# A hybrid decoder layer: expert bias as one product of 96 stacked rows, a buffer of its own for the last store, four loads for the first expert rows, and a new order on VectorE

**Trace summary.** How to read it: one execution, slowest core, us unless ns; L and a number is a source line. 1 busy time by engine, 2 the same in 40 slices (tenths; PEclk the granted TensorE clock), 3 DMA queues, 4 the chain that set the end, 5 groups by cost and what they waited for, 6 DMA issues and landing times. The chain is left out here.

```text
span 1492.5 us, 21068 instructions
## 1 busy us (share of the span) xinstructions
PE 1431.0 (96%) x6853; PEld 1168.5 (78%) x6853; DVE 1240.5 (83%) x1059; ACT 1039.8 (70%) x978; POOL 206.0 (14%) x270
## 2 busy tenths in 40 slices
PE   5989996899999999999999999999999999999996
PEld 5768774688888888888888888888888888888674
DVE  4337846799999899999999999899999999998976
ACT  5468613577777777777777777777777777777654
POOL 6000014301111111111111111111111111110000
PEclk9999997899999999999999999999999999999998
DMA  9023423799999999999999999999999999998631
GB/s 329 26 68 104 169 86 150 295 414 398 377 381 369 377 377 371 385 380 362 379 375 369 370 376 374 368 371 381 371 380 374 373 375 378 375 377 291 237 132 43
DMA packets 109048, 465.88 MB, mean 312 GB/s; under 512 B 19434, under 2 KB 25074, under 8 KB 76250
## 3 DMA queue, kind: packets, MB, share of 16 engines
q1 hardware_dynamic: 93482, 445.24, 78.3%
q0 software_dynamic: 14912, 18.94, 3.6%
q10 hardware_dynamic: 624, 1.31, 0.3%
HBM read 457.50 MB, written 24.96 MB: 323 GB/s over the span
## 5 line engine op out<-in xcount | busy, mean ns | idle before, releaser
L1653 DVE TENSOR_TENSOR pair_lo<-w_slot,pair_hi 128x2048 fp32r<-128x2048 f32 x384 | 870.8, 2290 | 99.8 <-ACT pair_hi L1186 99.8
L1186 ACT ACTIVATE pair_hi<-w_slot 128x2048 fp32r<-128x2048 f32 x384 | 737.4, 1922 | 238.1 <-PE bank L2315 168.5
L2312 PE MATMUL bank<-pair_hi,xg_hi 128*128 128x512 f32 x1024 | 279.9, 396 | 1.8 <-issue 1.8
L2312 PE MATMUL bank<-pair_hi,xg_lo 128*128 128x512 f32 x1024 | 275.4, 391 | 0.0
L2315 PE MATMUL bank<-pair_lo,xg_hi 128*128 128x512 f32 x1024 | 274.9, 391 | 0.0
L2312 PEld LDWEIGHTS bank<-pair_hi,xg_hi 128*128 128x128 f32 x1024 | 191.3, 189 | 47.9 <-issue 10.0
L2312 PEld LDWEIGHTS bank<-pair_hi,xg_lo 128*128 128x128 f32 x1024 | 193.5, 189 | 40.8
L2315 PEld LDWEIGHTS bank<-pair_lo,xg_hi 128*128 128x128 f32 x1024 | 192.9, 188 | 40.0
L2333 PE MATMUL bank<-pair_hi,aT_hi 128*128 128x512 f32 x496 | 135.8, 396 | 0.0
L2338 PE MATMUL bank<-pair_lo,aT_hi 128*128 128x512 f32 x496 | 133.0, 390 | 0.0
L2333 PE MATMUL bank<-pair_hi,aT_lo 128*128 128x512 f32 x496 | 132.9, 390 | 0.0
(11 more groups left out here) (350 smaller groups left out, 1459.2 us busy)
## 6 DMA issues: line engine op xcount, KB each, us to landing
w_slot<-in_w_gu SPq DMA_DIRECT2D x256, 1024.0 KB, 7.0
w_slot<-in_w_dn SPq DMA_DIRECT2D x128, 1024.0 KB, 7.1
raw<-in_w_in SPq DMA_DIRECT2D x3, 2048.0 KB, 22.6
y_in<-expert_rows SPq DMA_DIRECT2D x3, 2048.0 KB, 10.8
raw<-in_w_o SPq DMA_DIRECT2D x2, 2048.0 KB, 8.9
raw<-in_w_ple_gate SPq DMA_DIRECT2D x2, 2048.0 KB, 12.4
uq<-in_x_prompt SPq DMA_DIRECT2D x4, 512.0 KB, 8.1
x_rows<-in_x_prompt SPq DMA_DIRECT2D x4, 512.0 KB, 5.2
```

Of the source, the lines that this page charges most:

```text
L1186: nc.scalar.activation(pair_hi[pair(b, k)][:], w_slot[k + down][:], ACT.Copy).then_inc(hi_ready, 1)
L1653: mine(nc.vector.tensor_tensor(pair_lo[pair(b, k)][:], w_slot[k + down][:], pair_hi[pair(b, k)][:].bitcast(F32), ALU.subtract), lo_ready)
L2312: nc.tensor.matmul(bank[:, n, :], x[:, c, :], w_hi[:, n * CB:(n + 1) * CB], start=False, stop=False)
```

**Old kernel.**

| | before |
|---|---|
| time, median of 3 | 1495.93 us (1495.89 to 1500.62) |
| span of the profiled execution | 1492.5 us |
| TensorE (PE) busy | 1431.0 us (96%) |
| VectorE (DVE) busy | 1240.5 us (83%) |
| ScalarE (ACT) busy | 1039.8 us (70%) |
| stretch 1398 to 1418 | PE 20.00, DVE 19.68, ACT 8.85 of 20 us |
| stretch 1418 to 1430 | PE 11.78, DVE 7.96, ACT 5.99 of 12 us |
| stretch 1430 to 1470 | PE 40.00, DVE 30.95, ACT 23.17 of 40 us |
| stretch 1470 to 1492.5 | PE 8.88, DVE 10.74, ACT 10.48 of 22.5 us |

**Computes.**

```python
h = h + mix                                   # gated MLP and attention, not touched here
logits = rmsnorm(h, g_moe) @ w_router + b_router
top_val, top_idx = lax.top_k(logits, 4)       # 4 of 32 experts
gates = softmax(top_val)
# each token, for each of its experts e:
#   y_e = clamped_swiglu(x @ w_gu[e] + b_gu[e]) @ w_dn[e] + b_dn[e]
h = h + sum_e(gates_e * y_e)
gate = sigmoid(rmsnorm(h, g_ple) @ w_ple_gate)
h = h + gate * (ple @ w_ple_proj)             # 256 -> 1024
y = rmsnorm(h, g_final)
```

**Change tried.** Five things are done, all at the end of the kernel. The biases of the experts are loaded three times, one under another (96 rows), and split: rows 0 to 63 keep the high part, rows 64 to 95 the low part. The turned gates are stacked high, low, high in the same way, so that one pair of fp32r matmuls over 96 rows gives the three partial products that belong together. The last block's rows are copied to `y_last` (the space of `xg`) and stored from there, with the indices loaded ahead. The first tile's expert rows come in four loads and not in two. VectorE's list is put in another order. The bias products of the last two tiles move on TensorE behind the first gate product of tile 0, the one of the last tile into another pair of banks.

```diff
--- before.py
+++ after.py
@@ -618,20 +618,23 @@
     wp_lo = at("wp_lo", [P, PC, D], F32R, RAW + 4 * HALF_B)
     wp_hi = at("wp_hi", [P, PC, D], F32R, UP)
     ple_in = at("ple_in", [P, NT, PLE], F32, RAW + 5 * HALF_B)
-    b_down = at("b_down", [E, D], F32, RAW + 5 * HALF_B + NT * PLE * 4)
+    b_down = at("b_down", [3 * E, D], F32, RAW + 5 * HALF_B + NT * PLE * 4)
     gain_pT = at("gain_pT", [P, KC], F32, BIAS + 2 * D * 4 - 64)
     gain_f = at("gain_f", [P, D], F32, BIAS)
     ple_in_s = at("ple_in_s", [NS, PLE], F32, BIAS + D * 4)
+    y_last = xg
     y_in = [at(f"y_in_{i}", [P, TOPK, D], F32, x) for i, x in enumerate((RAW + 10 * HALF_B, XG))]
     o = SPLIT
     h_in = scratch("h_in", [P, TILES, D])
     emb = scratch("emb", [P, TILES, D])
     squares = scratch("squares", [P, D])
     sg = scratch("sg", [P, D])
+    b_parts = at("b_parts", [3 * E, D], F32R, o - D * 4)
     sfT_at = o
     fT_hi = [scratch(f"fT_hi_{i}", [P, KC, P], F32R) for i in range(2)]
     fT_lo = [scratch(f"fT_lo_{i}", [P, KC, P], F32R) for i in range(2)]
     assert o <= LOOP
+    MID, END3 = slice(E, 2 * E), slice(2 * E, 3 * E)
     sfT = at("sfT", [P, 2, 2, 4, NS], F32R, sfT_at)
 
     def turned_end(t, j, low):
@@ -642,7 +645,7 @@
     pT_hi = [scratch(f"pT_hi_{i}", [P, PC, P], F32R) for i in range(NT)]
     pT_lo = [scratch(f"pT_lo_{i}", [P, PC, P], F32R) for i in range(NT)]
     o = BIAS + D * 4 + PLE * 4
-    gT = [scratch(f"gT_{i}", [E, P]) for i in range(NT)]
+    gT = [scratch(f"gT_{i}", [3 * E, P], F32R) for i in range(NT)]
     f_stat = scratch("f_stat", [P, 8 * TILES])
     assert o <= BIAS + 2 * D * 4 - 64
 
@@ -654,6 +657,8 @@
         "moe_ready", "f_ss", "f_rstd", "fT_banked", "fT_hi_ready", "fT_lo_ready"))
     ple_gate_done, ple_proj_done, sg_ready, out_ready, out_ss, y_final, out_stored = (sem(n) for n in (
         "ple_gate_done", "ple_proj_done", "sg_ready", "out_ready", "out_ss", "y_final", "out_stored"))
+    y_part_landed = [y_first_landed, x_res_landed[1], x_res_landed[2], y_in_landed[0]]
+    Y_PART = [16, 32, 32, 16]
     y_by_token = expert_rows.rearrange("(k t) n -> t k n", k=TOPK)
     y_p, y_s = y_prompt[0], y_sample[:, 0, :]
 
@@ -772,7 +777,8 @@
             sp.wait_ge(lo_ready, piece(nb - 1, 5) + 1)
             sp.dma_start(wp_raw[:], w_pp_v).then_inc(raw_landed[2], 16)
             sp.dma_start(ple_in[:], p_prompt[0, 0].rearrange("(n p) d -> p n d", p=P)).then_inc(ple_landed, 16)
-            sp.dma_start(b_down[:], b_dn[0]).then_inc(b_down_landed, 16)
+            for i in range(3):
+                sp.dma_start(b_down[i * E:(i + 1) * E, :], b_dn[0]).then_inc(b_down_landed, 16)
             down(nb - 1)
             sp.dma_start(gain_f[:], g_final.rearrange("(o d) -> o d", o=1).to_broadcast([P, D])).then_inc(gain_landed, 16)
             sp.wait_ge(h_stored, 16 * TILES)
@@ -783,8 +789,8 @@
 
 
             sp.wait_ge(y_stored, 16 * nb)
-            sp.dma_start(y_in[0][:, 0:2, :], y_by_token[0:P, 0:2, :]).then_inc(y_first_landed, 16)
-            sp.dma_start(y_in[0][:, 2:TOPK, :], y_by_token[0:P, 2:TOPK, :]).then_inc(y_in_landed[0], 16)
+            for k in range(TOPK):
+                sp.dma_start(y_in[0][:, k, :], y_by_token[0:P, k, :]).then_inc(y_part_landed[k], 16)
             for t in range(1, TILES):
                 if t >= 2:
                     sp.wait_ge(moe_ready, t - 1)
@@ -940,8 +946,14 @@
                 bias(b + 1)
                 fetch(b + 2)
                 store(b - 1)
+            pool.dma_start(idx_in[:], slot_table[bass.ds((nb - 1) * P, P), :]).then_inc(idx_in_landed, 16)
             store(nb - 2)
-            store(nb - 1)
+            pool.wait_ge(idx_in_landed, 16 * (nb + 1))
+            pool.wait_ge(y_ready, nb)
+            pool.sem_inc(indices_seen, 1)
+            pool.indirect_dma_start(expert_rows, bass.IndirectOffsetOnAxis(idx_in[:, 1:2], 0), y_last[:], None,
+                                    bounds_check=last_row, oob_is_err=False).then_inc(y_stored, 16)
+            pool.wait_ge(y_stored, 16 * nb)
 
         @block.scalar
         def _(act):
@@ -1280,7 +1292,8 @@
                     act.wait_ge(bdn_done, 1)
                     act.wait_ge(ple_proj_done, 1)
                 b = bank[:, 2 + t % 2, :]
-                nc.scalar.activation(gT[i][:, 0:R], b[0:E, 0:R], ACT.Copy)
+                nc.scalar.activation(gT[i][0:E, 0:R], b[0:E, 0:R], ACT.Copy)
+                nc.scalar.activation(gT[i][END3, 0:R], b[0:E, 0:R], ACT.Copy)
                 nc.scalar.activation(pT_hi[i][:, :, 0:R], b[:, P:P + PC * R].rearrange("p (c r) -> p c r", c=PC),
                                      ACT.Copy).then_inc(turned_read, 1)
 
@@ -1353,7 +1366,14 @@
             nc.scalar.activation(wp_hi[:], wp_raw[:], ACT.Copy).then_inc(wg_hi_ready, 1)
             gate_hi(0, range(KC))
             gate_hi(1, range(HALFK))
-            y_out(nb - 1, piece(nb, 3) + 1, 0)
+            act.wait_ge(b_down_landed, 48)
+            act.wait_ge(half_used, piece(nb, 2) + 1)
+            nc.scalar.activation(b_parts[:], b_down[:], ACT.Copy).then_inc(wg_hi_ready, 1)
+            act.wait_ge(half_used, piece(nb, 3) + 1)
+            act.wait_ge(xg_landed, 16 * (nb + 1))
+            for s in range(2):
+                last_y = nc.scalar.activation(y_last[:, s * CB:(s + 1) * CB], bank[:, s, :], ACT.Copy)
+            last_y.then_inc(y_ready, 1)
             inputs(2)
             inputs(3)
             gate_hi(1, range(HALFK, KC))
@@ -1816,6 +1836,7 @@
                 dve.wait_ge(turned_read, t + 1)
                 if t == NT:
                     dve.wait_ge(ple_proj_done, 1)
+                nc.vector.tensor_tensor(gT[i][MID, 0:R], bank[0:E, 2 + t % 2, 0:R], gT[i][0:E, 0:R].bitcast(F32), ALU.subtract)
                 mine(nc.vector.tensor_tensor(pT_lo[i][:, :, 0:R],
                                              bank[:, 2 + t % 2, P:P + PC * R].rearrange("p (c r) -> p c r", c=PC),
                                              pT_hi[i][:, :, 0:R].bitcast(F32), ALU.subtract), pT_lo_ready)
@@ -1825,16 +1846,16 @@
                 if t == 0:
                     dve.wait_ge(h_in_landed, 32)
                 dve.wait_ge(bdn_done, t + 1)
-                mine(nc.vector.tensor_tensor(h_in[0:R, t, :], h_in[0:R, t, :], two_banks(4, R), ALU.add), h_biased)
+                mine(nc.vector.tensor_tensor(h_in[0:R, t, :], h_in[0:R, t, :], two_banks(6 if t == NT else 4, R), ALU.add), h_biased)
 
             def add_experts(t):
 
                 R = ROWS[t]
                 h = h_in[0:R, t, :]
                 for k in range(TOPK):
-                    if k == 0 and t == 0:
-                        dve.wait_ge(y_first_landed, 16)
-                    elif k == 0 or (k == 2 and t == 0):
+                    if t == 0:
+                        dve.wait_ge(y_part_landed[k], Y_PART[k])
+                    elif k == 0:
                         dve.wait_ge(y_in_landed[t % 2], 16 * (t // 2 + 1))
                     mine.settle()
                     mine(nc.vector.scalar_tensor_tensor(h, y_in[t % 2][0:R, k, :], gates[0:R, t, k:k + 1], h, ALU.mult, ALU.add),
@@ -1884,7 +1905,7 @@
 
             def split_gate(w, chunks):
 
-                dve.wait_ge(wg_hi_ready, w + 1 + chunks.stop // HALFK if w else 2)
+                dve.wait_ge(wg_hi_ready, (3 if chunks.stop == HALFK else 5) if w else 2)
                 for c in chunks:
                     last = nc.vector.scalar_tensor_tensor(wg_lo[w][:, c, :], raw[w][:, c, :], gain_pT[:, c:c + 1],
                                                           wg_hi[w][:, c, :].bitcast(F32), ALU.mult, ALU.subtract)
@@ -1895,20 +1916,22 @@
             dve.wait_ge(wg_hi_ready, 1)
             mine(nc.vector.tensor_tensor(wp_lo[:], wp_raw[:], wp_hi[:].bitcast(F32), ALU.subtract), wg_lo_ready)
             split_gate(0, range(KC))
-            add_bias(0)
+            dve.wait_ge(wg_hi_ready, 4)
+            mine(nc.vector.tensor_tensor(b_parts[END3, :], b_down[END3, :], b_parts[END3, :].bitcast(F32), ALU.subtract), wg_lo_ready)
             inputs(2)
             inputs(3)
+            add_bias(0)
+            add_bias(1)
+            add_experts(0)
+            inputs(4)
             split_gate(1, range(HALFK))
-            add_bias(1)
-            split_gate(1, range(HALFK, KC))
-            inputs(4)
-            add_bias(2)
-            add_experts(0)
-            add_bias(3)
             f_lo(0)
             norm_in(0)
+            add_bias(2)
+            split_gate(1, range(HALFK, KC))
+            add_experts(1)
+            add_bias(3)
             add_bias(4)
-            add_experts(1)
             dve.wait_ge(gain_landed, 80)
             for t in range(TILES):
                 if t >= 1:
@@ -2388,14 +2411,16 @@
                 last.then_inc(turned_in, 1)
 
             def down_bias(t):
-                pe.wait_ge(turned_read, t + 1)
+                pe.wait_ge(pT_lo_ready, t + 1)
                 if t == 0:
-                    pe.wait_ge(b_down_landed, 16)
```

(16 more changed lines are left out.)

**After the run.** The kernel now needs 0.67% more time.

| | before | changed |
|---|---|---|
| time, median | 1496.12 us (1495.89 to 1500.62, 4 runs) | 1506.13 us (1505.33 to 1507.31, 4 runs) |
| ratio, 95% interval | | 1.0067 [1.0055, 1.0079] |
| the same, measured again on one chip with two experiments | 1495.46 us (17 runs) | 1506.28 us (6 runs), 1.0072 [1.0060, 1.0085] |

The account below looks back on a forecast made before the run. TensorE was taken to carry the end: about 7 us of bias work removed, against the b_down split stall, embedding copies and VectorE's order, net +5.2 us ahead of a TensorE-bound tail. Forecast 1501.1 us, range 1497.5 to 1504.5.

Parts of the forecast that it names:

- the lower clock behind a wait: TensorE's end: no term for it; cheap matmuls taken at 0.23 us spacing, +5.2 us all ahead of a TensorE-bound tail.
- the late landing of the last down weights: Before the last down product: no term for it; the sum names no delay from the added loads of b_down.
- the steps of the projections: Projections 2 and 3 on TensorE: steps of about 3.8 us, no longer 4.86, each waiting for its embedding copy.
- The wait for the split of `b_down`: First bias product: TensorE stands still from 1398.0 to about 1403.8, behind VectorE's first gate split and the subtraction (1.2 us).
- VectorE's order: Before tile 1's turn: expert addition ends at 1434.7, not 1429.5, behind bias 2 and half a gate split; TensorE waits about 4 us.
- Saved work: Five bias products on TensorE: each falls from 1.98 us to about 0.5, saving about 7 us.
- The last store: End of kernel: starts some 1.3 us earlier and expert rows arrive earlier, but VectorE never idled for them, so little gain.

**Why the prediction was right in direction and too small.**

Main cause, measured: the changed kernel is 10 us slower (ratio 1.0067, and 1.0072 when timed again) because TensorE, which carries the end, waits 2.99, 4.76 and 3.39 us in three places, and runs at half clock behind each. For the second and third wait the cause is shown by moving work: with the second shortened the kernel took 3 us less, without the third 5.5. The forecast was slower, 1501.1 us, 5.2 us above before; the time was 1506.13, outside the range of 1497.5 to 1504.5. The two waits that the forecast named are there, in its places and for its reasons. What failed is the rest of the sum: it put two things at nothing, the lower clock behind a wait and the late landing of the last down weights, and it sized the steps of the projections 0.4 us too small.

- **The wait for the split of `b_down`.** The forecast had TensorE idle until 1403.8 (5.8 us later than before), because the first bias product now stands behind VectorE's first gate split (5.4 us) and a subtraction (1.2). Measured in the profile that lies beside the one before: 4.76 us of waiting, first bias product 8.3 us later than before. With that product moved behind projection 0 the kernel took 1503.29 us, 3 us less. The forecast was right in cause. The start was 2.5 us later than forecast: 2.0 from the late down weights, and 0.4 from small ScalarE copies (0.8 us added, 0.4 forecast).
- **VectorE's order.** The forecast had tile 1's expert addition end at 1434.7 behind bias 2 and half a gate split, a wait of about 4 us. Measured 3.39 us of waiting; from tile 0's turn to tile 1's 14.1 us, forecast 14.5. Putting the half split and the bias into VectorE's 4.3 us of idle time, one edit, took the kernel to 1501.53 us, 5.5 us less by the ratio. No other single edit gave as much. It gave more than the wait, since the slow stretch behind the wait went with it: from tile 1's turn to tile 2's it was 11.79 us and not 13.46.
- **The failed step: the clock.** The sum took each wait at its length and all work behind it at the spacing of the rows before, 0.23 us a matmul. In the runs the granted clock fell to 0.50 (1.2 GHz) behind every wait of 2 us and more. Measured: 1.6 us between the turns of tiles 1 and 2, where nothing else was changed (13.46 and 11.84), and 1.9 us between the first bias product and projection 1 (8.22 us, and 6.33 with TensorE kept busy by matmuls of no use during the wait, when the clock stayed at 1.00). Together 3.5 us of the 11.9 by which that profile's last chain started later. In the other profile of the changed kernel, 10.95 us later, the second of the two was shorter (7.13 us from bias product to projection, so 0.8 lost), and both together 2.4. Keeping the engine busy in that one wait did not shorten the kernel (1.0063), so what the clock costs is read from the stretches and not from a time, but for the third wait, where wait and clock went together.
- **The second missing term: the last down weights.** The forecast took the two added loads of `b_down`, 256 KB, as free. They are issued ahead of the 4 MB of down weights that TensorE needs next, and while they land the DMA engines move 193 GB/s and not 388. With the three loads alone the kernel before took 1500.33 us, 1.0018 [1.0006, 1.0030]. With the loads issued behind the weights the rate stays at 375 GB/s and more until the first pieces have landed. In six profiles with three loads ahead TensorE waited 2.5 to 5.7 us before the last down product (mean 3.5), in five with one load 1.1 to 2.4 (mean 1.9), in two with the three loads behind the weights 1.2 and 0.4, in four with 2 MB of gate weights moved behind the down weights not at all. What it is worth in the changed kernel is less sure: one load alone gave 0.7 us (1.0062), the three loads behind the weights 2 us, the 2 MB of gate weights behind them 1.8, none of them beyond the uncertainty.
- **The projections.** Forecast: steps of 3.8 us, because each waits for the embedding copy that the long bias product used to hide. Measured 4.2. Right in kind, 0.4 too small three times.
- **Saved work.** A bias product fell from 1.9 us to 0.47 (two of them in 0.93 us), as forecast; for five that is 7 us. Only 0.65 us of it can be seen between the first bias product and the turn of tile 0 (1.7 in the other profile), since waits, embedding copies and the clock took it back. The last store, in a buffer of its own, and the four loads brought nothing, as forecast (the kernel before with these alone: 1.0011 [1.0002, 1.0021]).

Laid out by stretch, forecast and measured against before: to the first bias product +5.8 and +8.3; to the turn of tile 0 -3.7 and -0.7; to tile 1, +3.0 and +2.7; to tile 2, 0 and +1.6. The sums are +5.1 and +11.9. By the times the loss is 10.0 and 10.8 us, less than 11.9. In every other profile the time of the profiled execution stood 1.6 us above the span; if that holds here, the profiled execution of before, span 1492.5 us, took 1494.1 and was one of its faster ones. The direction was forecast for the right reasons; that the range was missed by only 1.6 us owes something to that as well, for what the sum lacked comes to 6 to 7 us in the profiles.

The cheap product was not the fault. With one load, the bias products behind their own projections, a VectorE order that fills its idle time and the gate weights behind the down weights, the kernel took 1494.79 us, 0.9986 [0.9977, 0.9994]. Even there TensorE waits 3.0 us for the split of `b_down`, and moving the product once more only moved the wait: VectorE's gate split of 5.4 us starts when ScalarE has written the high parts, and in both orders it sets that stretch. What a shorter one would give was not tried. How much of the late landing belongs to the two loads and how much comes and goes by itself stays open within some 2 us.

**What to carry to other kernels.**

Before work is taken off the engine that carries a stretch, ask which engine must now deliver something new to it, and what stands ahead of that delivery in its list: here 7 us of TensorE work was exchanged for a place in the queue behind 5.4 us on VectorE. In an engine's fixed order, put work that nobody waits for into its idle time and never ahead of what the carrying engine waits for; one such swap gave 5.5 us. Count a TensorE wait of 2 us or more as itself plus what the lower clock behind it takes: in this kernel 1.5 to 2.6 us in seven profiles with the same wait before tile 1's turn, and 0.8 to 1.9 behind the wait for `b_down`. Ask of every load ahead of a large one whether it is needed first: three small loads to 32 partitions held up 4 MB, and with them issued behind all four of its pieces the fourth was still late.

**What the runs showed of the hardware.**

- The waits of 2.99 to 4.76 us in the changed kernel had stretches at a granted clock of 0.50 about or behind them, of 3.4 to 7 us, then full clock again. The same was seen at every other wait of 2 us and more in this part of the runs. At single waits of 1.06 to 1.74 us the rows show full speed, but at one of 1.03 us, in the kernel before with the gate weights late, some 3 us at 0.50 began 1.5 us behind its end; why it fell there is open. With four float32 matmuls placed into the 4.8 us wait the clock was 1.00 in the 4 us behind it. The Trainium skill, page "TensorE: Matmul & The Clock Gate", section "What's actually happening", has a gate that sets the clock by how busy the engine has been; this pair of runs agrees.
- The same wait of 3.4 us before tile 1's turn cost differently: from that turn to the next it was 13.39 to 13.48 us in five profiles and 14.37 and 14.40 in two, against 11.84 without the wait.
- Three 128 KB loads to 32 partitions went with a lower rate of everything on the DMA engines, from 388 to 193 GB/s at a busy share of 1.03; the slowest 2 us stretch at this place had 193 to 258 GB/s in six profiles with three such loads ahead of the weights, 261 to 324 in five with one, 374 and 375 in two with none. The share of busy time did not show it; the bytes did.
- The same kernel's last down weights landed at different times: TensorE's wait for them with the three loads ahead was between 2.46 and 5.71 us. With 2 MB less issued ahead of them they landed 4.9 to 5.0 us after issue (median of the four pieces) in four profiles, and 7.9 to 13.2 in all others. That the times of the kernel lie closer together for it is not shown: they lay within 2.5 us of each other in 11 runs of the kernel before so changed, but within 3.4 in six of the changed kernel, which by itself lay within 2.1.
